# Keeping the split layer weights of the first sequence in DRAM and reading them back for the second

### Which function is being tuned?

```python
h = x @ w_in                                   # 1024 -> 3328, split into f_in, q, k, v, g
f_branch = fourier_mix(f_in) @ w_fo
a_branch = window_attention(q, k, v, sink) @ w_ao
merged = gates[..., :D_MODEL] * f_branch + gates[..., D_MODEL:] * a_branch
x = layer_norm(DEEPNORM_ALPHA * x + merged @ w_out, ln1_g, ln1_b)
# peer(x): keys give 128 indices eidx and gates per row
act = gelu(einsum('cd,chkd->chk', x, u[eidx]))
cm = einsum('chk,chkd->cd', gate * act, v[eidx])
ple = sigmoid(x @ ple_wg) * (p @ ple_wp)
x = layer_norm(DEEPNORM_ALPHA * x + cm + ple, ln2_g, ln2_b)
```

### What was edited?

For the prompt each weight tile's `hi` and `lo` are also stored to DRAM (1 MB a tile, 69 tiles); a buffer is split into anew only when its stores have landed. For the sample the layer reads these pairs back into three buffers of 8 KB a partition, which lie over the former raw, `hi` and `lo` buffers, and nothing is split there by ScalarE or GpSimd. GpSimd gathers without a break from the layer's start. VectorE adds 10 rows before attention, 2 for each of the 8 attention units as before, and 7 for every four tiles after that: 125 rows by the end of the layer instead of 75. The rows in the later stages per step stay as they were, except in the last stage, which takes what is left (179 rows instead of 229). `reloaded` is true for all expert tiles, so `MADE` is empty. The loops of TensorE in the sample's layer are unrolled.

```diff
 GATHERS = NT * HK
 ROWS_DEEP = 4
-UNIT_ROWS = 2
-LAYER_ROWS = 7
+START_ROWS, UNIT_ROWS = 10, 2
 GAP_ROWS, GAPS = 2, 10
 BATCH_ROWS = 2
-FIRST_VALUES = 3
+FIRST_VALUES = 18
+PAIRS = 3
+NORM_PROMPT_AT = 4
 
 
 def rows_before(j):
 
-    return j + LAYER_ROWS
-
-
-def rows_fetched(j):
-
-    return max(0, j - 6) if j < MERGE_AT else j + LAYER_ROWS + 4
+    return START_ROWS + UNITS * UNIT_ROWS + 7 * (j - MERGE_AT) // 4
+
+
+def reloaded(n):
+
+    return True
...
 
         act_dram = nc.dram_tensor("act_dram", (SEQS, NKEYS, P, T), F32, kind="Internal").ap()
         g_dram = nc.dram_tensor("g_dram", (PIECES, P, NKEYS, PIECE), F32, kind="Internal").ap()
+        pair_dram = nc.dram_tensor("pair_dram", (LAYER_TILES, P, 2, D), F32, kind="Internal").ap()
         lo_dram = nc.dram_tensor("lo_dram", (NKEYS, P, D), F32, kind="Internal").ap()
         start_dram = nc.dram_tensor("start_dram", (NT, P, D), F32, kind="Internal").ap()
         resid_dram = nc.dram_tensor("resid_dram", (NT, P, D), F32, kind="Internal").ap()
         w_raw = at("w_raw", 42, [P, 2, D])
         w_hi = at("w_hi", 50, [P, 2, D], F32R)
         w_lo = at("w_lo", 58, [P, 2, D], F32R)
+
+        pair = at("pair", 42, [P, PAIRS, 2, D], F32R)
 
         u_lo_at = [42, 46, 62, 58]
...
                 sp.dma_start(w_raw[:, slot, :], source).then_inc(w_in[slot], 16)
 
+            def keep_w(m):
+                slot = m % 2
+                sp.dma_start(pair_dram[m, :, 0, :], w_hi[:, slot, :].bitcast(F32)).then_inc(w_kept[slot], 16)
+                sp.dma_start(pair_dram[m, :, 1, :], w_lo[:, slot, :].bitcast(F32)).then_inc(w_kept[slot], 16)
+
+            def load_pair(j):
+                sp.dma_start(pair[:, j % PAIRS].bitcast(F32), pair_dram[j]).then_inc(pair_in[j % PAIRS], 16)
+
             def load_layer(s, first, last):
 
                 for j in range(first, last):
-                    load_w(s * STREAM + j, (s * STREAM + j) % 2, weights[j])
+                    if s:
+                        sp.wait_ge(w_used, made(STREAM + j - PAIRS))
+                        load_pair(j)
+                    else:
+                        load_w(j, j % 2, weights[j])
+                        if j >= 2:
+                            keep_w(j - 2)
 
             def load_ln(nth):
...
                 for slot in range(DEEP):
                     load_u(slot)
                 if s == 0:
+                    for j in (LAYER_TILES - 2, LAYER_TILES - 1):
+                        sp.wait_ge(w_lo_made[1], made(j))
+                        keep_w(j)
                     sp.wait_ge(ple_added, 2)
                     for tt in range(NT):
...
                                 sp.dma_start(start_dram[tt], early[:, tt, :]).then_inc(start_stored, 16)
-                        if n >= EXPERT_TILES - 2:
-                            j = n - (EXPERT_TILES - 2)
-                            lo = 1 - j
-                            sp.wait_ge(w_used, made(mu + EXPERT_TILES - DEEP + lo))
-                            sp.wait_ge(u_lo_stored[lo], 16 // DEEP * EXPERT_TILES)
-                            load_w(STREAM + j, (STREAM + j) % 2, weights[j])
+                    for k in range(2):
+                        if kept_before(EXPERT_TILES + k):
+                            sp.wait_ge(u_lo_stored[k], 16 * kept_before(EXPERT_TILES + k))
+                    sp.wait_ge(w_used, made(mu + EXPERT_TILES - DEEP + 1))
+                    for slot in range(2):
+                        sp.wait_ge(w_kept[slot], 16 + 32 * len(range(slot, LAYER_TILES, 2)))
+                    load_pair(0)
+                    sp.wait_ge(w_used, made(mu + EXPERT_TILES - 1))
+                    load_pair(1)
+                    for k in range(2, DEEP):
+                        if kept_before(EXPERT_TILES + k):
+                            sp.wait_ge(u_lo_stored[k], 16 * kept_before(EXPERT_TILES + k))
+                    load_pair(2)
                     sp.wait_ge(start_stored, 16 * NT)
                 else:
-                    for k, free in enumerate((mu - 2, mu - 1, mu - 1, mu - 2)):
-                        if k < 2:
-                            sp.wait_ge(w_lo_made[1], made(free))
-                        else:
-                            sp.wait_ge(w_used, made(free))
...
             act.sem_inc(g_copied, 4)
             act.sem_inc(act_made, 2)
 
+            for slot in range(2):
+                act.sem_inc(w_kept[slot], 16)
+
             def split_w(s, m, slot):
 
-                act.wait_ge(w_in[slot], landed(m - s * EXPERT_TILES, slot))
+                if s:
+                    return
+                act.wait_ge(w_in[slot], landed(m, slot))
+                act.wait_ge(w_kept[slot], 16 * (m - slot) + 16)
                 act.wait_ge(w_used, slot_free(m))
                 act.activation(w_hi[:, slot, :], w_raw[:, slot, :], ACT.Copy).then_inc(w_hi_made, 1)
...
                 def split_u(n):
                     slot = n % DEEP
                     act.wait_ge(u_in[slot], deep_landed(e0 + n, slot))
-                    act.wait_ge(w_used, slot_free(mu + n))
+                    if s and n < 2:
+                        act.wait_ge(w_used, made(mu - 2))
+                    else:
+                        act.wait_ge(w_used, slot_free(mu + n))
+                    if s == 0 and n < 2:
+                        for kept in range(2):
+                            act.wait_ge(w_kept[kept], 16 + 32 * len(range(kept, LAYER_TILES, 2)))
                     act.activation(w_hi[:, (mu + n) % 2, :], u_raw[:, slot, :], ACT.Copy).then_inc(w_hi_made, 1)
 
...
                     fetch_value()
                     rows_asked += 1
 
-            for j in range(LAYER_TILES):
-                m = STREAM + j
-                if j == 0:
-                    pool.wait_ge(u_lo_stored[2], 16 // DEEP * EXPERT_TILES)
-                if j == 1:
-                    pool.wait_ge(w_used, made(STREAM - 1))
-                    pool.wait_ge(u_lo_stored[3], 16 // DEEP * EXPERT_TILES)
-                split_w(m, m % 2)
-                if j == 0:
-                    for slot in range(DEEP):
-                        pool.wait_ge(act_stored[slot], 16 + 16 // DEEP * EXPERT_TILES)
-                    pool.wait_ge(row_i_made, NT)
-                if j < 6:
-                    for _ in range(FIRST_VALUES):
-                        fetch_value()
-                if j == 6:
-                    pool.wait_ge(resid_stored, 16 * NT)
-                    for tt in range(2):
-                        fetch_acc(tt)
-                fetch_rows(rows_fetched(j))
+            for slot in range(DEEP):
+                pool.wait_ge(act_stored[slot], 16 + 16 // DEEP * EXPERT_TILES)
+            pool.wait_ge(row_i_made, NT)
+            for _ in range(FIRST_VALUES):
+                fetch_value()
+            pool.wait_ge(resid_stored, 16 * NT)
+            for tt in range(2):
+                fetch_acc(tt)
+            for n in MADE:
+                m = STREAM + LAYER_TILES + n
+                fetch_rows(rows_at_tile(n))
+                pool.wait_ge(w_hi_made, STREAM + n + 1)
+                split(u_lo[n % DEEP][:], w_hi[:, m % 2, :], u_raw[:, n % DEEP, :])
             fetch_rows(GATHERS)
...
                                           ps[rows, 3, :].rearrange("p (a b q) -> p a b q", a=2, b=2)[:, :, half, :],
                                           o_hi0[rows, 2 * g:2 * g + 2, cols_of(blk)].bitcast(F32), ALU.subtract).then_inc(o_lo_made, 1)
 
+                if s:
+                    add_rows(START_ROWS)
                 dve.wait_ge(mix_in, 32 * (s + 1))
                 scores(0)
...
                 return pe.matmul(where, ll, rh, start=False, stop=last)
 
-            def columns(where, m, slot, act_hi, act_lo, k0=0, kn=KD):
+            def large(s, m, slot):
+                return pair[:, (m - STREAM) % PAIRS, 0, :] if s else w_hi[:, slot, :]
+
+            def small(s, m, slot):
+                return pair[:, (m - STREAM) % PAIRS, 1, :] if s else w_lo[:, slot, :]
+
+            def arrived(s, m, half):
+                if s:
+                    pe.wait_ge(pair_in[(m - STREAM) % PAIRS], 16 * ((m - STREAM) // PAIRS + 1))
+                else:
+                    pe.wait_ge(w_lo_made[half], made(m))
```

More of the change, by code:

```diff
@@ L105, in rows_at_choice, with kept_before, made_upto, rows_at_tile @@
     return ROWS_LAYER + GAPS * GAP_ROWS * (tt + 1)
+RELOADED = [n for n in range(EXPERT_TILES) if reloaded(n)]
+MADE = [n for n in range(EXPERT_TILES) if not reloaded(n)]
+def kept_before(n):
+    return len([m for m in RELOADED if m < n and m % DEEP == n % DEEP])
+def made_upto(n):
+    return len([m for m in MADE if m <= n])
+def rows_at_tile(n):
+    gates = n - GATES_AT
+    return ROWS_LAYER + GAPS * GAP_ROWS * NT * n // GATES_AT if gates < 0 else rows_at_batch(min(gates, GATE_BATCHES))
 def rows_at_batch(batch):
@@ L250, in encoder @@
         w_used = sem("w_used")
```

(116 more changed lines are left out.)

7 lines of the change are left out of this document (2 added, 5 removed).

### What did one profiled run look like?

The page is one execution under the profiler, slowest core; times in us unless marked ns, Lnnn a source line. Parts: engine busy times, 40 slices in busy tenths (PEclk is TensorE's granted clock), DMA queues, the critical chain, the costliest instruction groups (busy, mean ns, idle before and its releaser), DMA issues.

```text
span 3473.8 us, 40747 instructions
## 1 busy us (share of the span) xinstructions
PE 3240.2 (93%) x14740; PEld 2654.7 (76%) x14740; DVE 1972.3 (57%) x3363; ACT 1093.1 (31%) x1496; POOL 2047.1 (59%) x1568
## 2 busy tenths in 40 slices
PE   7999899999999999787889999999997999999997
PEld 6588787888888875566778888788886777777775
DVE  3511318992000007323437999788885877787778
ACT  2522223333222235211222333344453222222221
POOL 3044345565444474566476556577775888788883
PEclk9999899999999999888899999999998999999998
DMA  4022237777777853444349999899999999999995
GB/s 162 17 90 97 79 102 252 242 240 242 241 241 242 266 183 119 153 143 146 113 154 351 372 365 367 315 398 394 395 392 389 318 337 342 333 334 338 328 333 201
DMA packets 302660, 879.73 MB, mean 253 GB/s; under 512 B 44688, under 2 KB 77968, under 8 KB 299920
## 3 DMA queue, kind: packets, MB, share of 16 engines
q1 hardware_dynamic: 211216, 604.46, 49.9%
q0 software_dynamic: 91264, 272.96, 22.0%
HBM read 701.11 MB, written 176.16 MB: 253 GB/s over the span
## 4 chain that ended last, share of the span: by engine, by line
PE 67%; POOL 17%; issue 5%; DVE 5%; DMA 3%; ACT 1%; DVEq 1%; SPq 0%; POOLq 0%; ACTq 0%
PE ps L1198 20%; PE ps L1200 20%; PE ps L1199 20%; POOL value L750 8%; POOL v_row L767 8%; PE ps L1446 3%; DMA v_row<-in_v_rows,row_i 2%; POOL w_lo L716 1%; DVE acc L861 1%; PE ps L1376 1%; PE ps L1297 1%; DMA w_raw<-in_weights 1%; ACT probs L531 1%; PE ps L1339 0%; PE ps L1282 0%
## 5 line engine op out<-in xcount | busy, mean ns | idle before, releaser
L1198 PE MATMUL ps<-xt_hi,w_hi 128*128 128x512 f32 (+1 forms) x2800 | 1140.8, 407 | 63.9 <-POOL w_lo L716 53.1
L1199 PE MATMUL ps<-xt_lo,w_hi 128*128 128x512 f32 (+1 forms) x2800 | 1089.3, 389 | 0.0
L767 POOL DMA_INDIRECT v_row<-in_v_rows,row_i x512 | 691.9, 1351 | 502.2 <-DVE acc L861 396.7
L1200 PE MATMUL ps<-xt_hi,u_lo 128*128 128x512 f32 x2048 | 801.0, 391 | 0.0
L861 DVE SCALAR_TENSOR_TENSOR acc<-v_row,share,acc 128x1024 f32<-128x1024 f32 x512 | 663.1, 1295 | 190.9 <-DMA v_row<-in_v_rows,row_i 152.1
L750 POOL DMA_INDIRECT value<-act_dram,value_i x512 | 633.0, 1236 | 155.2 <-issue 154.9
L1198 PEld LDWEIGHTS ps<-xt_hi,w_hi 128*128 128x128 f32 x2800 | 537.0, 192 | 158.7 <-POOL w_lo L716 60.8
L1199 PEld LDWEIGHTS ps<-xt_lo,w_hi 128*128 128x128 f32 x2800 | 537.1, 192 | 84.2 <-issue 0.5
L716 POOL TENSOR_TENSOR w_lo<-w_raw,w_hi 128x512 fp32r<-128x512 f32 x276 | 355.3, 1310 | 388.6 <-ACT w_hi L464 387.6
L716 POOL TENSOR_TENSOR u_lo<-u_raw,w_hi 128x512 fp32r<-128x512 f32 x256 | 362.1, 1436 | 342.1 <-ACT w_hi L615 329.1
L1198 PE MATMUL ps<-w_hi,a_hi 128*128 128x512 f32 x1024 | 405.4, 396 | 61.0 <-DVE a_lo L1170 60.9
(11 more groups left out here) (174 smaller groups left out, 3651.1 us busy)
## 6 DMA issues: line engine op xcount, KB each, us to landing
u_raw<-in_u_t SPq DMA_DIRECT2D x256, 512.0 KB, 6.4
w_raw<-in_weights SPq DMA_DIRECT2D x138, 512.0 KB, 3.3
lo_dram<-u_lo SPq DMA_DIRECT2D x128, 512.0 KB, 5.1
act_dram<-act_t SPq DMA_DIRECT2D x256, 256.0 KB, 5.2
u_lo<-lo_dram SPq DMA_DIRECT2D x128, 512.0 KB, 7.6
u_raw<-in_v_rows SPq DMA_DIRECT2D x128, 512.0 KB, 5.9
g_dram<-g_tile SPq DMA_DIRECT2D x16, 2048.0 KB, 13.2
act_in<-act_dram SPq DMA_DIRECT2D x128, 256.0 KB, 6.6
```

Of the source, the lines that this page charges most:

```text
L767: pool.indirect_dma_start(out=v_row[:, i % ROWS_DEEP, :], out_offset=None, in_=v_rows, in_offset=bass.IndirectOffsetOnAxis(ap=row_i[:, tt, ...
L1198: pe.matmul(where, lh, rh, start=first, stop=False)
L1199: pe.matmul(where, lh, rl, start=False, stop=False)
L1200: return pe.matmul(where, ll, rh, start=False, stop=last)
```

### How long did it take before?

| what | before |
|---|---|
| the profiled execution, its own time / its span | 3475.6 / 3473.8 us |
| PE / DVE / ACT / POOL busy | 3240.2 / 1972.3 / 1093.1 / 2047.1 us |
| moved over DMA | 879.73 MB, 253 GB/s over the span |
| store of one 512 KB `lo` tile, issue to landing (median) | 5.1 us |
| load of one 512 KB weight tile, issue to landing (median) | 3.3 us |
| sample's layer, 1250 to 1760 us: GpSimd's row gathers waiting for VectorE's adds | 147.6 us |
| same stretch: first matmul of a tile waiting for GpSimd's split | 63.9 us |

### What happened to the run time?

Change in run time: -2.2%.

The changed kernel takes 3398.93 us (median of 4 runs, 3391.74 to 3401.22) against 3475.8 us: 0.9776 of the time before, 95% interval 0.9759 to 0.9793. The profiled execution took 3391.74 us with a span of 3389.9 us; 83.9 us less span than the profiled execution before. TensorE is busy for 3212.3 us (95%), GpSimd for 1904.4 us (56%), and DMA moves 988.38 MB where it moved 879.73 MB.

The account below looks back on a forecast made before the run. A GpSimd and VectorE loop was taken to hold TensorE in the sample's layer, with GpSimd nearly bounding the last stage. 3476 - 65 (split) - 45 (last stage) + 10 (stores) = 3376 us, range 3335 to 3425 us.

Parts of the forecast that it names:

- The split out of the loop of GpSimd and VectorE: Sample's layer from the merge on: matmuls would need only the pair's load, no split; 65 us gained.
- the 67 and 8 us of the forecast's own working: Sample's layer: 29 tiles at 5.42 instead of 7.75 us give 67 us, the first cycle some 8 more.
- The 10 us that it took off for GpSimd: Merge: GpSimd's 1.75 rows a tile need 5.8 us, so pace settles above TensorE's 5.42 us; only 65 us taken.
- Fewer rows in the last stage: Last stage: 179 rows need 591 us of GpSimd instead of 743, so TensorE's 694 us bounds; 45 us gained.
- what the forecast called possible: Last stage: 60 us possible gain, of which the forecast took 45 us.
- The prompt's stores: Prompt's layer: each tile's buffers are free only when 1 MB has landed; 10 us added.

### Why was the forecast right in direction, and what it left out?

The kernel became 77 us faster (3475.8 to 3398.93 us) where 100 us were forecast, with a range that held the result. The main cause of the gain: in the sample's layer TensorE no longer waits for a split that stands behind gathers in GpSimd's program (81.6 us), and 50 rows less are left for a last stage in which GpSimd was nearly the limit (60.7 us).

- *The split out of the loop of GpSimd and VectorE: 65 us forecast.* The mechanism was right, the term too small. From the end of the projections to the end of the queries the layer takes 385.1 us instead of 466.7 us, so 81.6 us. The 32 tiles of the merge and of `w_out` give 73.7 us of it (254.7 to 180.9 us), near the 67 and 8 us of the forecast's own working. The 10 us that it took off for GpSimd were hardly lost: a tile takes 5.64 us, where it had 5.42 us as TensorE's pace and 5.8 us as GpSimd's. From there to the end of the queries another 11.8 us are won, for which the forecast had no term; before the change, the second tile of the queries waited 10.1 us for its split. Attention got 3.9 us longer. With the pairs kept but the rows at their old places the stretch takes 387.7 us: the pairs alone give this gain.
- *Fewer rows in the last stage: 45 us forecast.* Right, undersized. The stage takes 704.1 us instead of 764.8 us, 60.7 us less, which is what the forecast called possible: 128 tiles at 5.5 us, TensorE's pace. TensorE's waits there for VectorE's split fell from 60.9 to 16.1 us, and VectorE's waits for rows to land from 121.6 to 0.2 us. With the rows put back the stage takes 760.7 us.
- *The prompt's stores: 10 us forecast.* The mechanism was right (a buffer is free only when its pair has landed), the term was too small: 18.8 us. About 10 us of it have come up by the last query and some 4 us more in the gate of `p`; over the whole layer the splits wait 102.2 us for stores, in 35 places, most of it hidden behind TensorE. The last 5 us come from one wait of 9.59 us for all pairs ahead of the first expert tile, which the forecast didn't price. With three pairs stored instead of 69 the prompt's layer is as long as before, 538.9 us to its end against 538.1 us.
- *The start of the sample's layer: no term.* This is the step that failed. The sum took the eleven projection tiles as unchanged, but they take 119.7 us instead of 73.3 us. There GpSimd now starts with 46 gathers without a break, where it had three at a time between splits, and while they run TensorE issues one matmul every 1.4 to 2.8 us. With the gathers begun two tiles later, the loss moves to later tiles (103.3 us); with a run of only the first 18 it shrinks (82.4 us, one run); with the same gathers from the same moment but in threes, the stretch takes 67.9 us and the kernel 3365 us. So the dense, unbroken run is the cause, shown by putting breaks into it, and not the gathers as such or TensorE's unrolled stream. Whether the pauses count or the lower rate that comes with them (24 gathers in 60 us instead of 42), no run separates.

The four differences, 81.6 + 60.7 - 18.8 - 46.4 = 77.1 us, with 6.6 us from small ones, make up 83.7 of the 83.9 us between the profiled executions. Two forecast gains were too small by 32 us together, which hid most of the missing 46 us. So it is in part luck that the range held the result.

How a run of gathers holds up TensorE is not settled. The gaps between TensorE's instructions there are near multiples of 0.70 us, which looks like a supply of instructions one at a time, and the slow issue comes 11 to 20 us after the first gather. But what TensorE had finished was told late as well: the end of its first tile, at 1280.6 us, reached ScalarE and SyncE at 1319.5 us. So the supply of instructions, the signals, or something behind both may be held up; no run tells these apart. DMA isn't full there: from 1262 to 1278 us, when the slow issue had begun, 0.01 MB moved. The queues in the slow stretch, 1262 to 1330 us (packets, MB, share of 16 engines' time):

```profile
q0 software_dynamic: 3172, 8.41, 41.9%
q1 hardware_dynamic: 306, 2.24, 9.4%
q14 instruction: 1, 0.01, 0.0%
```

The other instruction queue, q8, has a packet between 1260 and 1262 us and the next only after 1330 us, while elsewhere it has one about every 28 us. The Trainium skill (Runtime: NRT & Kernel Launch, section Instruction fetch mechanics) says that each engine's sequencer streams its instructions in 16 KB blocks of 256 through a DMA queue of its own, ahead of their use. The packets fit that, as 28 us hold about 124 matmuls of 0.227 us with their weight loads, and the 70 us without a packet hold 124 as well; but by that rule the instructions of the slow stretch were fetched before it, so the trace shows no fetch that the gaps could wait for. Nor is a long run of gathers always enough: in the last stage of the kernel before, GpSimd gathers with few breaks too, but takes 1.4 us for each, plus 0.3 us of pause, beside DMA engines that are 91% busy, and TensorE's idle time there is put down to waits for VectorE, not to its issue. A test with the same run slowed to that pace wasn't made.

### What carries over to other kernels?

When a change frees an engine, look at what that engine will do first: here the freed GpSimd turned a rationed set of gathers into one unbroken run, and this cost 46 of the 142 us that the two changes gave. Ration such work by the consumer's progress (here six gathers and then groups of three were small enough), and check that its first user does not come up short: with these breaks the rows that attention's start waits for came late, and the rest of the layer took 400.1 us instead of 385.1 us. Storing a result for later use is priced where the buffer is next needed and at the stage's end, where everything stored is awaited at once.

### What did the runs show of the hardware?

- While GpSimd issues indirect gathers every 1.25 to 1.5 us without a break, with the DMA engines half busy (0.50 over 60 us), TensorE's instructions come at near multiples of 0.70 us, starting 11 to 20 us after the first gather; where the run simply ended, the slow issue ended 3 to 4.4 us after the last one. With gathers every 1.4 us beside loads, at 400 GB/s, TensorE kept its pace for 35 us.
- In the same stretch TensorE's finish signals come late: 39 us after the last matmul of the first tile, and 13 to 27 us for three tiles in the run whose gathers began two tiles later. With the gathers in threes the tiles' signals come within 0.1 us, and TensorE keeps its pace.
- TensorE's matmuls thinned out from 46 in 6 us (1260 to 1266 us, granted clock 0.99) to 19 in the next 9 us (0.75 in the mean); from 1275 to 1325 us the granted clock was 0.50, the lower of its two levels (1.2 GHz). So the first matmuls of 512 columns behind the slow stretch follow each other after 0.43 us, and the later ones, at the higher level again, after 0.23 us.
- Reading split pairs of 1 MB a tile, with 1.75 rows of 512 KB beside them, reached 348 to 358 GB/s (the stretches from 1500 to 1600 us) and held TensorE's pace to some 4%: 5.64 us a tile against 5.42 us.
